# Two-layer hybrid decoder step: 16 weight tiles, eight block loads, a rotation and several waits move to other places

### Which function is being tuned?

```python
for layer in range(2):
    hp, hs = rms_norm(y_prompt, norm_pre), rms_norm(y_sample, norm_pre)
    if layer == 0:
        qp, kp, vp, gp = diff_attn_project(hp, w_in_attn)      # and the same for hs
        op = diff_attn_prompt(qp, kp, vp, lam, slopes)
        osm = diff_attn_sample(qs, ks_, vs, cache_k, cache_v, page_table, lam, slopes)
        out = diff_attn_output                                 # (head_norm(o) * subln * silu(g)) @ w_out
    else:
        qp, kp, vp, gp = ret_project(hp, w_in_ret, pos_prompt) # q and k rotated by position
        op, sp = retention_prompt(qp, kp, vp, log_g)           # chunks of 128
        ss, osm = retention_chunk(state_ret, qs, ks_, vs, log_g)
        out = ret_output                                       # (head_norm(o) * silu(g)) @ w_out
    y_prompt = y_prompt + rms_norm(out(op, gp), norm_post)
    y_sample = y_sample + rms_norm(out(osm, gs), norm_post)
```

### What was edited?

In `attention_tail` every eighth tile of the first half is left out, and 68 instead of 52 tiles are spread over the slots from 136 on. In `norm_between` the eight `load_quads` are issued one every eight tiles from tile 66 on, instead of all at tile 54, and three normalization steps come one or three tiles later. Before the heads of layer 1, the first loads of weights come two to four products earlier (their order is otherwise kept), the barrier `relay_area` is left out, and the rotation of head 0 is done by VectorE instead of GpSimd. In each head the load of the gate and its silu come six and five slots earlier, and the gate of a tile waits for that tile's own normalization instead of all that stand before it; the sample tile's gate comes four slots earlier. In `norm_last` the sums of squares come two or three slots later, and the first group one slot later.

```diff
@@ attention_tail
     for n in range(128):
-        at = merge(at, {n: proj.tile()})
-    for n in range(52):
-        at = merge(at, {136 + n * 9 // 4: proj.tile()})
+        if n % 8 != 7:
+            at = merge(at, {n: proj.tile()})
+    for n in range(68):
+        at = merge(at, {136 + n * 117 // 68: proj.tile()})
@@ retention_work
-        put(-13 + which, Stage("rope", which=which))
+        put(-13 + which, Stage("rope", which=which, early=h == 0))
     loads["g"].a["split"] = splits.get(h - 1)
-    put(38, loads["g"])
-    put(49, Stage("silu_g"))
+    put(32, loads["g"])
+    put(44, Stage("silu_g"))
...
-    put(30, Stage("ret_norm", t=4))
+    norms = [Stage("ret_norm", t=t) for t in range(5)]
+    put(30, norms[4])
...
-    put(55, Stage("gate", t=4))
+    put(51, Stage("gate", t=4, norm=norms[4]))
     for t in range(4):
-        put(51 + t, Stage("ret_norm", t=t))
-        put(58 + 3 * t, Stage("gate", t=t))
+        put(51 + t, norms[t])
+        put(58 + 3 * t, Stage("gate", t=t, norm=norms[t]))
@@ norm_between
-    at = {3: lambda: n.transpose(2), 4: lambda: n.square(3), 8: lambda: n.scale(3), 12: lambda: n.square(4), 20: lambda: n.transpose(3),
-          24: lambda: n.scale(4), 36: lambda: n.transpose(4),           54: lambda: prods.load() + prods.load()}
+    at = {3: lambda: n.transpose(2), 4: lambda: n.square(3), 11: lambda: n.scale(3), 13: lambda: n.square(4), 20: lambda: n.transpose(3),
+          27: lambda: n.scale(4), 36: lambda: n.transpose(4),           }
+    quads = prods.load() + prods.load()
+    at.update({66 + 8 * n: (lambda x=x: [x]) for n, x in enumerate(quads)})
@@ norm_last
-    at = {first + 8 * s + 10: [Stage("y_sq", s=s, scaled=True)] for s in range(6)}
+    at = {first + 8 * s + 13: [Stage("y_sq", s=s, scaled=True)] for s in range(6)}
...
-    for n, t in enumerate((57, 65, 73)):
+    for n, t in enumerate((59, 67, 75)):
...
-    at = merge(at, {first + 68: [soon]}, {first + 70: turn(0, True, early, soon) + add(0, soon)},
+    at = merge(at, {first + 69: [soon]}, {first + 70: turn(0, True, early, soon) + add(0, soon)},
@@ plan
-    opening = {9: [Stage("load_rope")], 4: begun[0] + begun[1] + [first["q"], first["k"], first["v"]], 2: begun[2]}
+    opening = {9: [Stage("load_rope")], 7: begun[0], 6: begun[1], 4: [first["q"], first["k"], first["v"]], 2: begun[2]}
...
-    inputs += [Stage("relay_area"), Stage("pads")]
+    inputs += [Stage("pads")]
@@ TensorE, gate
-                pe.wait_ge(sem["o_scaled"], c.before("o_scaled"))
+                pe.wait_ge(sem["o_scaled"], c.after(norm, "o_scaled"))
@@ VectorE: new, with the same five operations as GpSimd's rope_, which returns if early
+            def rope_(g, which, early):
+                if not early:
+                    return
...
+                dve.wait_ge(sem["kz_ready"], c.before("kz_ready"))
+                dve.wait_ge(sem[f"qk_in{which}"], c.before(f"qk_in{which}"))
+                dve.wait_ge(rope_in, 16)
+                tt = v.tensor_tensor
+                o.link(tt(rt[:, 0, :], mine[:, 1, :], sin[:, 0, :], MUL))
+                o.link(tt(rt[:, 1, :], mine[:, 0, :], sin[:, 0, :], MUL))
+                o.link(tt(mine[:], mine[:], cos.broadcast_to([128, 2, T]), MUL))
+                o.link(tt(mine[:, 0, :], mine[:, 0, :], rt[:, 0, :], SUB))
+                tt(mine[:, 1, :], mine[:, 1, :], rt[:, 1, :], ADD).then_inc(sem["rotated"], 1)
+                dve.wait_ge(sem["rotated"], c.done("rotated"))
```

More of the change, by code:

```diff
@@ L1496, in rs_state, with gate @@
                     mm(bank[4 + j][:, :], kz[rows, g_, e * 128:(e + 1) * 128], rvz[rows, :]).then_inc(sem[f"full{4 + j}"], 1)
-            def gate(g, t):
+            def gate(g, t, norm):
                 n, R = 6 + t % 2, TILES[t][1] if t < 4 else 128
-                pe.wait_ge(sem["o_scaled"], c.before("o_scaled"))
+                pe.wait_ge(sem["o_scaled"], c.after(norm, "o_scaled"))
                 free(n)
@@ L2184, in pads @@
                 v.memset(rvz[:], 0.0).then_inc(sem["kz_ready"], 1)
+            def rope_(g, which, early):
+                if not early:
+                    return
+                mine = (rqT, rkT)[which]
+                cos, sin = [rope[:, n * T:(n + 1) * T].rearrange("p (o t) -> p o t", o=1) for n in range(2)]
+                dve.wait_ge(sem["kz_ready"], c.before("kz_ready"))
[8 more added lines that the diff above has]
+                dve.wait_ge(sem["rotated"], c.done("rotated"))
             def rs_keys(g):
@@ L2331, in _ @@
                                 soft_norm=soft_norm, e_transpose=e_transpose, e_new=e_new_, mix=mix, sample_sq=sample_sq, sample_spread=sample_spread,
-                                sample_gate=sample_gate, carry=carry, split_g=split_g, pads=pads, quad_sum=quad_sum, quad_split=quad_split,
+                                sample_gate=sample_gate, carry=carry, rope=rope_, split_g=split_g, pads=pads, quad_sum=quad_sum, quad_split=quad_split,
                                 product_drain=lambda o, bank, **a: product_drain(o_=o, bank_=bank, **a), x_rec=x_rec, x_mix=x_mix, x_mix_split=x_mix_split,
@@ L2398, in x_weigh, with rope_ @@
                 nc.gpsimd.tensor_tensor(xn[0:R, t % 2, :], xt[0:R, t, :], norm_row[0:R, :], MUL).then_inc(sem["x_weighed"], 1)
-            def rope_(g, which):
+            def rope_(g, which, early):
+                if early:
+                    return
                 mine = (rqT, rkT)[which]
```

### Where does the old version spend its time?

How to read it: one execution, slowest core, us unless ns; L and a number is a source line. 1 busy time by engine, 2 the same in 40 slices (tenths; PEclk the granted TensorE clock), 3 DMA queues, 4 the chain that set the end, 5 groups by cost and what they waited for, 6 DMA issues and landing times.

```text
span 3544.7 us, 65358 instructions
## 1 busy us (share of the span) xinstructions
PE 3364.5 (95%) x25284; PEld 2971.6 (84%) x25284; DVE 2118.8 (60%) x3215; ACT 1118.7 (32%) x1646; POOL 221.0 (6%) x167
## 2 busy tenths in 40 slices
PE   7998999999999999888899999999998999999997
PEld 7987887778778877678899999999998777777787
DVE  4466565656665566446666766766664445656655
ACT  4222222222222232214333333333332343223223
POOL 1000000000000000002000000000002222222200
PEclk9999999999999999999999999999999999999999
DMA  5466888788888888753423333333334566555544
GB/s 175 148 203 208 280 273 276 248 271 283 261 262 273 277 272 272 243 178 129 156 99 118 120 111 110 122 123 116 122 99 164 195 214 205 197 196 193 193 133 149
DMA packets 477798, 679.31 MB, mean 192 GB/s; under 512 B 32561, under 2 KB 283570, under 8 KB 474354
## 3 DMA queue, kind: packets, MB, share of 16 engines
q1 hardware_dynamic: 434882, 618.88, 53.1%
q10 hardware_dynamic: 42192, 55.98, 4.5%
q0 software_dynamic: 416, 0.28, 0.1%
HBM read 583.92 MB, written 89.52 MB: 190 GB/s over the span
## 4 chain that ended last, share of the span: by engine, by line
PE 83%; DVE 6%; issue 3%; DMA 3%; ACT 3%; SPq 1%; POOL 1%; DVEq 0%; ACTq 0%; POOLq 0%
PE low_banks L1267 54%; PE high_banks L1267 25%; PE high_banks L1270 3%; DVE WL L1897 2%; DMA area<-in_cache_v 1%; ACT WH L1580 1%; SPq L1155 1%; DVE area L1998 1%; DMA WR<-in_w_in_ret 1%; DMA WR<-in_w_in_attn 1%; ACT area L1580 0%; DVE x_rows L1924 0%; ACT XH L1580 0%; DVE area L2244 0%; DMA area<-in_x_prompt 0%
## 5 line engine op out<-in xcount | busy, mean ns | idle before, releaser
L1267 PE MATMUL low_banks<-XH,WH 128*128 128x288 f32 (+2 forms) x4632 | 1129.2, 311 | 55.1 <-DVE WL L1897 30.7
L1267 PE MATMUL low_banks<-XH,WL 128*128 128x288 f32 (+2 forms) x4632 | 1065.7, 297 | 0.0
L1267 PE MATMUL low_banks<-XL,WH 128*128 128x288 f32 (+2 forms) x4632 | 1063.0, 297 | 0.0
L1267 PEld LDWEIGHTS low_banks<-XH,WH 128*128 128x128 f32 x4632 | 771.9, 191 | 204.1 <-issue 152.8
L1267 PEld LDWEIGHTS low_banks<-XL,WH 128*128 128x128 f32 x4632 | 774.7, 190 | 0.0
L1267 PEld LDWEIGHTS low_banks<-XH,WL 128*128 128x128 f32 x4632 | 774.5, 190 | 0.0
L1267 PE MATMUL high_banks<-area 128*32 128x256 f32 (+8 forms) x4720 | 629.4, 466 | 37.5 <-DMA area<-in_cache_v 14.1
L1267 PEld LDWEIGHTS high_banks<-area 128*32 128x32 f32 (+2 forms) x4720 | 273.2, 139 | 253.0 <-issue 179.2
L1580 ACT ACTIVATE WH<-WR 128x1024 fp32r<-128x1024 f32 x272 | 287.3, 1056 | 516.0 <-PE low_banks L1267 451.3
L1897 DVE TENSOR_TENSOR WL<-WR,WH 128x1024 fp32r<-128x1024 f32 x272 | 347.4, 1277 | 162.8 <-ACT WH L1580 157.4
L1998 DVE STREAM_TRANSPOSE area<-area 128x512 f32<-128x512 f32 x512 | 334.3, 691 | 105.4 <-PE high_banks L1267 63.6
(11 more groups left out here) (179 smaller groups left out, 3268.0 us busy)
## 6 DMA issues: line engine op xcount, KB each, us to landing
area<-in_cache_k SPq DMA_DIRECT2D x512, 256.0 KB, 4.8
area<-in_cache_v SPq DMA_DIRECT2D x512, 256.0 KB, 5.3
area<-in_w_in_ret SPq DMA_DIRECT2D x162, 512.0 KB, 5.8
WR<-in_w_in_attn SPq DMA_DIRECT2D x136, 512.0 KB, 5.4
WR<-in_w_out_ret SPq DMA_DIRECT2D x66, 512.0 KB, 3.7
area<-in_state_ret SPq DMA_DIRECT2D x64, 512.0 KB, 7.7
out<-area SPq DMA_DIRECT2D x64, 512.0 KB, 7.0
WR<-in_w_in_ret SPq DMA_DIRECT2D x38, 512.0 KB, 3.7
```

Of the source, the lines that this page charges most:

```text
L1267: return nc.tensor.matmul(out, a, b, start=start, stop=stop, skip_group_check=True)
```

### How fast was the old version?

| | |
|---|---|
| time, median of 3 runs | 3545.34 us (3545.16 to 3545.62) |
| profiled execution: its own time / span | 3546.52 us / 3544.7 us |
| TensorE matmul busy | 3364.5 us (95%) |
| TensorE weight load busy | 2971.6 us (84%) |
| VectorE busy | 2118.8 us (60%) |
| ScalarE busy | 1118.7 us (32%) |
| GpSimd busy | 221.0 us (6%) |
| chain that ended last | TensorE 83%, VectorE 6%, DMA 3%, ScalarE 3% |
| HBM | 583.92 MB read, 89.52 MB written |

### What did the forecast say?

The prediction took the kernel as bound nearly everywhere by TensorE's stream of weight tiles, with gains only where TensorE stands still. Its terms, 8 + 12 + 11 + 11 + 1 = 43 us, gave 3545.3 - 43 = 3502 us, likely 3490 to 3517.

### What happened to the run time?

Change in run time: -0.84%.

The changed kernel takes 3515.68 us (median of 6 runs, 3512.55 to 3516.94), the kernel before 3545.48 us beside it: a ratio of 0.9916 (95% interval 0.9903 to 0.9928), 29.8 us less. The profiled execution took 3512.97 us, with a span of 3511.0 us.

What follows compares the result with a forecast made beforehand.

Steps and rivals of the forecast that it cites:

- Sixteen tiles moved in the last half pair of layer 0: Last half pair, layer 0: tiles save up to 12.6 us, mostly absorbed in 12.0 us of value-strip waits; 8 us counted.
- the first half is TensorE's: Last half pair, layer 0: TensorE busy 148.6 of 160 us, so 16 fewer tiles take up to 12.6 us off.
- Block loads spread over the tiles: Between the layers: eight blocks issued at once delay the next chunk, TensorE waits 11.1 us; spread over 56 tiles, 12 us gained.
- Opening of layer 1: Start of layer 1's head work: earlier loads, no barrier and rotation on VectorE take away 11 us of waits.
- The gate's wait for other tiles' normalizations in the heads: Heads: sample tile's gate waits for all five normalizations, 12.4 us in 7 waits; waiting only for its own gains 11 us.
- a wait removed is time gained: Heads: of the sample gate's 12.4 us of waits, 11 us were counted as gain, its own normalization being long done.
- The last edge: Last edge of the kernel: the change there is worth about 1 us.

### Why the time came out inside the range, with two of five terms wrong

The change brings 29.8 us (3545.5 to 3515.7), and the main causes are two of its edges: the eight block loads between the layers, spread out, and the opening of layer 1's heads. With the blocks put back alone the kernel takes 3529.6 us, 13.9 more; with the opening put back alone 3532.4 us, 16.7 more, of which 12.5 lie in the stretches concerned. The prediction, 3502 us with 3490 to 3517, summed five gains to 43 us. Here is each against what was measured.

1. *Sixteen tiles moved in the last half pair of layer 0: 8 us forecast*, as fewer tiles would shorten the first half, and the second would take them into its waits. Wrong. With that part undone the kernel takes 3515.9 us, the same; in the traces the half pair is 3.5 us shorter undone (272.7 against 276.2). The tiles did fill waits between the value strips, from 12.0 down to 4.2 us. What failed is the step "the first half is TensorE's", read from a busy share of 148.6 in 160 us. A half with 16 tiles fewer took as long as before, 176 us: TensorE waited more, and its matmuls ran at a mean granted clock of 0.96 instead of 0.98. With cached pages half as wide the half took 169.0 us in one run, so late key pages hold some 7 us of it. For the first three quarters the pages' transposes kept their distance whatever was changed. There the chain passed from TensorE to VectorE: of 127 us TensorE held 112.6 before and 86.1 after, VectorE 11.4 and 33.6. So VectorE's work, in the order of its queue, stood right behind TensorE's; no run shortened it, and whether it alone sets that pace stays open.

2. *Block loads spread over the tiles: 12 us forecast.* Right: 13.9 us by the run. Eight loads issued in a row held back the next weight chunk, TensorE stood for 10.6 us, and then took 9.42 us for 48 matmuls. The prediction set 6.3 us against these 9.42, by matmuls of 288 columns; these have 320 and take 7.1 us at full clock, so the slow start cost 2.3 us and not 3.1. Besides, three normalization steps that come one to three tiles later brought 5.0 us, which the prediction did not count: with the blocks back the stretch is 57.0 us long, against 62.0 before.

3. *Opening of layer 1: 11 us forecast.* Right: TensorE's waits of 8.5 us for weights and 5.0 us for the rotation on GpSimd went down to 3.7 together, the opening from 29.2 to 19.9 us. VectorE does the ten operations of the rotation in 9.1 us, mostly under the first tiles, where GpSimd took 19.9. Earlier loads, barrier and rotation were undone together only, so their shares are not known; and of the 16.7 us some 4 lie in stretches that this part of the change does not touch, and are not explained.

4. *The gate's wait for other tiles' normalizations in the heads, 12.4 us: 11 us forecast.* Wrong: the seven heads after the first take 591.0 us against 591.3, and head 0 even 3.9 us more. The step that failed is that a wait removed is time gained. The 12.4 us for ScalarE did go; but at its earlier slot the gate waits for a bank that the last state update still holds (10.7 us), and with the gate back at its old slot that wait is 1.3 us, but TensorE waits for VectorE's sums instead (12.6 us, 5.0 at the earlier slot) at an unchanged 3515.9 us. Behind these sums VectorE is late at the edges of the heads: with ScalarE's store of the state moved back as well (3512.9 us), a weight split there takes 1.82 to 3.60 us instead of 1.22, while GpSimd rotates the next head's queries and keys. With the rotation moved behind that split it took 1.22 us at every edge, and the wait for the sums went from 9.8 to 1.6; the rotation then ended too late, and that kernel took 3527.7 us. What the heads would give with the rotation out of the way altogether was not tried.

5. *The last edge: 1 us forecast.* Mis-sized: it is 6.7 us shorter in the trace (111.3 to 104.6; the other kernels with this edge have 104.1 to 106.6), not undone by a run. VectorE's splits there, one to a step of eight tiles (start, duration), the kernel before and the changed one:

```profile
3475.39 1.22 DVE L1897 TENSOR_TENSOR WL<-WR,WH 128x1024 fp32r<-128x1024 f32 x1 [1.02 <-ACT WH L1580]
3476.65 1.93 DVE L1924 TENSOR_TENSOR x_rows<-low_banks,x_rows 128x288 f32<-128x288 f32 x4
3480.04 0.76 DVE L2265 TENSOR_TENSOR area<-area 128x576 f32<-128x576 f32 x1 [1.46 <-ACT area L1813]
...
3482.62 1.22 DVE L1897 TENSOR_TENSOR WL<-WR,WH 128x1024 fp32r<-128x1024 f32 x1 [1.02 <-ACT WH L1580]
```

```profile
3451.05 1.23 DVE L1901 TENSOR_TENSOR WL<-WR,WH 128x1024 fp32r<-128x1024 f32 x1
3452.49 0.95 DVE L1928 TENSOR_TENSOR x_rows<-low_banks,x_rows 128x288 f32<-128x288 f32 x2 [0.22 <-PE low_banks L1271]
3454.87 0.76 DVE L2285 TENSOR_TENSOR area<-area 128x576 f32<-128x576 f32 x1 [1.43 <-ACT area L1817]
...
3457.45 1.23 DVE L1901 TENSOR_TENSOR WL<-WR,WH 128x1024 fp32r<-128x1024 f32 x1
```

Before, a step took 7.23 us (3475.39 to 3482.62): in the chain VectorE's split and all four sums come first, then ScalarE's squares, then ScalarE's high part of the next weights, and only then the next split, which waits for it. With the squares three slots later two of the sums stand behind them, and a step takes 6.40 us, the 48 matmuls' own time (48 x 0.133 us). Six steps in a row had the longer time, which makes 5.0 of the 6.7 us. The prediction looked at the waits of this edge in total and not at the pace of its steps.

The two wrong terms promised 19 us and gave none, the half pair and head 0 lost 2 to 4 us each, and the normalization steps and the last edge, not counted or nearly so, gave 11.7: so the time lies in the range, 13.7 us above the likeliest one and 1.3 us below its upper end. That is luck: without these gains it would have come out above the range.

### What carries over to other kernels?

A wait that the profile puts down to one engine is only worth its time if nothing stands a step behind it; ask what the waiting engine needs next, and whether that would have been ready, before the wait enters a sum. A high busy share of an engine does not show that it sets a stretch's length: look for a chain that keeps its pace when the work changes, and compare the times of its own instructions (here the page transposes) from kernel to kernel. Loads that are not urgent belong one by one between the urgent ones of the same queue, not in a row ahead of them.

### What did the runs show of the hardware?

A VectorE operation with two inputs in SBUF can stretch while GpSimd computes: the 24 splits beside a rotation in the kernel before took 1.80 us in the median and up to 3.69, all 437 others 1.18 to 1.23. In one case the split ended 1.08 us after the GpSimd operation during which it had started, so it seems to have stood and not to have run slowly; GpSimd's next operation, of 128 x 576 elements, overlapped the split's end and took 2.27 us, where the one of the same size ahead of the split took 1.43. The Trainium skill, "SBUF — State Buffer", section "SBUF: two separate sides", says that VectorE and GpSimd share one pair of ports as an exclusive lock, taken for a whole instruction, also by a VectorE operation with two SBUF inputs against a GpSimd operation that reads SBUF. By that rule the trace agrees: 3.23 us beside the rotation, 1.22 with the rotation moved away.

After TensorE had stood for 10.6 us its first 48 matmuls took 9.42 us, and the 40 us around them have a granted clock of 0.87, a mean between its two levels of 1.2 and 2.4 GHz; with the stop gone it is 1.00 there. The matmuls just ahead of the stop, of the same width, start 0.147 us apart (1692.10 and 1692.25 us), 7.1 us for 48: the stop cost some 2.3 us beyond its own length.
